# The sample rows of the first stage, projected in four column groups of TensorE beside the last prompt tile's chain

## The edit

The seventeenth turn is taken out of the shared loop body and written by itself. The 8 sample rows are loaded 16 times over, so that all 128 rows of the x tile hold them, and the turned rows can be used 32 columns at a time. Seven projections run in two rounds: F, Q, G and K each in one group of 32 columns of the array, into 32 partitions each of bank 0; V, A and W the same way into bank 1. The exponentials, the addition and the reciprocal of F, Q and G are one operation each over 96 partitions. TensorE runs the first round before the last prompt tile's fourth score product, and the second round in two halves around that tile's outputs. VectorE takes the tile's third score before its gate. The sample's forget factors and queries go through one set of four transposes (before, two sets) into a small tile that one DMA stores.

```diff
-            body(TILES, 0, past=2, more=False)
+        ROUNDS = ((ZF, ZQ, ZG, ZK), (ZV, ZA, ZW))
+        def of_group(g):
+            i = [i for r in ROUNDS for i, x in enumerate(r) if x == g][0]
+            return slice(GROUP * i, GROUP * (i + 1))
...
-                    sp.dma_start(x[0:NS, :], A["x_sample"][:, 0, :]).then_inc(x_loaded, 16)
+            sp.dma_start(x[:], A["x_sample"][:, 0, :].unsqueeze(0).broadcast_to([P // NS, NS, D])).then_inc(x_loaded, 16)
...
+            def sample_terms(r, terms):
+                for t in terms:
+                    for g in ROUNDS[r]:
+                        last = nc.tensor.matmul(z_ps[r][of_group(g), :], xT[:, 0, t, of_group(g)],
+                                                w_in[:, t, Z_COLUMN[g]:Z_COLUMN[g] + 512], start=(t == 0), stop=(t == KT - 1),
+                                                tile_position=(0, of_group(g).start))
+                if t == KT - 1:
+                    last.then_inc(z_done, 1)
+            j, v = TILES - 1, 1
+            pe.wait_ge(xT_ready, 2 * TILES + 2)
+            pe.wait_ge(av_ready, TILES)
+            sample_terms(0, range(KT))
+            product(j, 3)
+            pe.wait_ge(gate_ready, TILES)
+            sample_terms(1, range(KT // 2))
+            output(j, v, 2)
+            output(j, v, 3)
+            update(j, v)
+            sample_terms(1, range(KT // 2, KT))
+            pe.wait_ge(sample_q_ready, 1)
+            transposes(0, [sig_f[:, h * P:(h + 1) * P] for h in range(HGH)], f_turned)
+            pe.wait_ge(hn_ready, TILES)
+            transposes(2, [hn[:, h * P:(h + 1) * P] for h in range(HGH)], hn_turned)
...
+            three = slice(0, 3 * GROUP)
+            act.wait_ge(rstd_variants, 2 * TILES + 2)
+            act.wait_ge(gate_ready, TILES)
+            act.wait_ge(z_done, 7 * TILES + 1)
+            nc.scalar.activation(exp_z[three, :], z_ps[0][three, :], ACT.Exp, scale=rstd_neg[three, 0:1]).then_inc(exp_f_ready, 1)
...
+            output_squares(TILES)
+            act.wait_ge(o_mean_ready, TILES)
+            guess_rsqrt(nc, act, o_guess[:], o_mean[:], o_log_ready, TILES, o_guess_ready)
...
+            def samples():
+                j, v = TILES - 1, 1
+                dve.wait_ge(attn_ready, HGH * j + 2)
+                scores(j, 2)
+                silu_gate(j, v)
+                scores(j, 3)
...
+                nc.vector.tensor_scalar(sig_f[three, :], exp_z[three, :], 1.0, None, ALU.add).then_inc(f_steps, 1)
+                dve.wait_ge(f_steps, 2 * TILES + 1)
+                nc.vector.reciprocal(sig_f[three, :], sig_f[three, :]).then_inc(f_steps, 1)
+                output_mean(j)
+                dve.wait_ge(f_steps, 2 * TILES + 2)
+                nc.vector.scalar_tensor_tensor(sig_f[of_q, :], z_ps[0][of_q, :], rstd[of_q, 0:1], sig_f[of_q, :], ALU.mult, ALU.mult)\
+                  .then_inc(sample_q_ready, 1)
+                dve.wait_ge(q_turned, TILES)
+                nc.vector.scalar_tensor_tensor(q_nat[of_g, :], z_ps[0][of_g, :], rstd[of_g, 0:1], sig_f[of_g, :], ALU.mult, ALU.mult)\
+                  .then_inc(sample_gate_ready, 1)
+                new_state(j, v)
+                output_end(j)
...
+                nc.vector.tensor_scalar(cols[:, 1], cols[:, 2], -1.0, 1.0, ALU.mult, ALU.add).then_inc(cols_ready, 1)
+                nc.vector.tensor_copy(cols[:, 0], t_ps[0][:, :, of_q.start:of_q.start + NS]).then_inc(cols_ready, 1)
+                hn_drain(j, 2)
+                rope(TILES)
...
             turns(dve, body)
-            dve.wait_ge(rotated, 2 * TILES + 2)
-            silu_gate(TILES, 0)
+            samples()
```

More of the change, by code:

```diff
@@ L156, in project_and_hgrn @@
         ones = sb("ones1", [P, 1])
+        cols = sb("cols1", [P, 3, HGH, NS])
         hn = sb("hn", [P, HGW])
@@ L194, in project_and_hgrn @@
                              "o_rstd_ready"))
+        sample_q_ready, sample_gate_ready, cols_ready = (sem(n + "1") for n in ("sample_q_ready", "sample_gate_ready", "cols_ready"))
         SPANS = 7
@@ L216, in turns @@
         def turns(eng, body):
-            body(0, 0, past=0, more=True)
-            body(1, 1, past=1, more=True)
+            body(0, 0, past=0)
+            body(1, 1, past=1)
             with eng.Fori(0, (TILES - 2) // 2) as i:
                 for u in range(2):
-                    body(2 * i + 2 + u, u, past=2, more=True)
-            body(TILES, 0, past=2, more=False)
+                    body(2 * i + 2 + u, u, past=2)
+        ROUNDS = ((ZF, ZQ, ZG, ZK), (ZV, ZA, ZW))
+        def of_group(g):
+            i = [i for r in ROUNDS for i, x in enumerate(r) if x == g][0]
+            return slice(GROUP * i, GROUP * (i + 1))
         block = ctx.enter_context(nc.Block())
@@ L260, in store_tile, with copy_cache, body @@
                   .then_inc(akT_stored, 16)
-            def body(n, u, past, more):
+            def copy_cache(j, rows):
+                for name in ("k", "v"):
+                    src = A["cache_attn_" + name][0].rearrange("b w h e -> b w (h e)")
+                    sp.dma_start(A[f"new_{name}_sample"][:, bass.ds(j * P, rows), :], src[:, bass.ds(j * P + 1, rows), :])\
+                      .then_inc(cache_stored, 16)
+            def body(n, u, past):
                 if past:
@@ L266, in body @@
                     sp.wait_ge(squares_done, n)
-                if more:
-                    sp.dma_start(x[:], A["x_prompt"][0, bass.ds(n * P, P), :]).then_inc(x_loaded, 16)
-                else:
-                    sp.dma_start(x[0:NS, :], A["x_sample"][:, 0, :]).then_inc(x_loaded, 16)
+                sp.dma_start(x[:], A["x_prompt"][0, bass.ds(n * P, P), :]).then_inc(x_loaded, 16)
                 if past == 0:
@@ L278, in body @@
                 if past:
[L280 to L284, removed]
+                    copy_cache(n - 1, P)
                 if past == 2:
@@ L289, in _, with of_sample @@
             turns(sp, body)
-            store_tile(TILES - 1)
-            store_hgrn(TILES - 1)
+            sp.wait_ge(xT_filled, 2 * TILES)
+            sp.wait_ge(squares_done, TILES)
+            sp.dma_start(x[:], A["x_sample"][:, 0, :].unsqueeze(0).broadcast_to([P // NS, NS, D])).then_inc(x_loaded, 16)
+            copy_cache(TILES - 1, P - 1)
+            for j in range(TILES - 2, TILES):
+                store_tile(j)
+                store_hgrn(j)
             sp.wait_ge(state_ready, HGH * TILES)
             sp.dma_start(A["new_hgrn_prompt"].rearrange("h k v -> k h v"), state[:]).then_inc(state_stored, 16)
[L296 to L300, removed]
+            def of_sample(g):
+                return slice(of_group(g).start, of_group(g).start + NS)
+            sp.wait_ge(sample_gate_ready, 1)
             sp.wait_ge(av_ready, TILES + 1)
             sp.wait_ge(v_ready, TILES + 1)
+            for c, src in ((SG, q_nat[of_sample(ZG), :]), (SV, v_nat[of_sample(ZV), 0]), (SAV, av[of_sample(ZW), :])):
+                sp.dma_start(S["sample"][:, c * 512:(c + 1) * 512], src).then_inc(state_stored, 16)
+            sp.wait_ge(cols_ready, 3)
+            sp.dma_start(S["sample_cols"], cols[:]).then_inc(state_stored, 16)
             sp.wait_ge(rotated, 2 * TILES + 2)
-            sp.wait_ge(gate_ready, TILES + 1)
-            for c, src in ((SV, v_nat[0:NS, 0]), (SAQ, qk[0:NS, 0:ATW]), (SAK, qk[0:NS, ATW:]), (SAV, av[0:NS, :]),
-                           (SG, gate[0:NS, :])):
+            for c, src in ((SAQ, qk[of_sample(ZA), 0:ATW]), (SAK, qk[of_sample(ZK), ATW:])):
                 sp.dma_start(S["sample"][:, c * 512:(c + 1) * 512], src).then_inc(state_stored, 16)
-            sp.wait_ge(state_stored, 16 * 9)
+            sp.wait_ge(state_stored, 16 * 7)
             sp.wait_ge(cache_stored, 32 * TILES)
@@ L350, in output, with update, body @@
                                  start=False, stop=True).then_inc(o_done, 1)
-            def body(n, u, past, more):
+            def update(j, v):
+                pe.wait_ge(k_after_ready, j + 1)
+                pe.wait_ge(akT_ready, j + 1)
+                for h in range(HGH):
+                    last = nc.tensor.matmul(t_ps[1][:, h, :], k_after[:, h * HGD:(h + 1) * HGD],
+                                            v_nat[:, v, h * HGD:(h + 1) * HGD], start=True, stop=True)
+                last.then_inc(update_filled, 1)
+            def body(n, u, past):
                 j, v = n - 1, 1 - u
@@ L386, in body @@
                         transposes(2, [q_nat[:, h * P:(h + 1) * P] for h in range(HGH)], q_turned)
-                    if more and g == 3:
+                    if g == 3:
                         pe.wait_ge(qT_ready, n + 1)
@@ L395, in body @@
                     if g == 4:
[L396 to L399, removed]
+                        product(n, 0)
+                        pe.wait_ge(xT_ready, 2 * n + 3)
+                        transpose_x(1)
                         if past:
@@ L403, in body @@
```

(116 more changed lines are left out.)

## The program it belongs to

```python
h = rmsnorm(xp, norm_mix_g[l])          # 2048 prompt rows
hq, hk, hv, hlf, zg, aq, ak, av = mixer_inputs(h, w_in[l], lb_all[l], pos_p)
hg_o, s_fin = hgrn2_recurrence(hq, hk, hv, hlf, s0)
...
h = rmsnorm(xs, norm_mix_g[l])          # 8 sample rows
hq, hk, hv, hlf, zg, aq, ak, av = mixer_inputs(h, w_in[l], lb_all[l], pos_s)
hg_o, s_new = hgrn2_recurrence(hq, hk, hv, hlf, state_hgrn[l])
```

## The kernel as it stood

| | |
|---|---|
| median of 3 runs | 3057.31 us (3053.98 to 3064.18) |
| the profiled execution | 3060.51 us, span 3058.7 us |
| TensorE busy in the span | 2783.3 us (91%) |
| VectorE busy in the span | 1965.8 us (64%) |
| last prompt tile's second score pair done on VectorE | 1027.15 us |
| first chain of the sample tile starts on TensorE | 1028.26 us |
| last operation of the first stage on VectorE ends | 1086.81 us |
| first load of the next stage is issued | 1091.07 us |
| 1008 to 1091 us: TensorE, VectorE, ScalarE busy | 73.38, 39.75, 15.30 us of 83 |
| granted TensorE clock, 1008 to 1091 us | 0.96 of full speed |

### One profiled run, no edit

The page is one execution under the profiler, slowest core; times in us unless marked ns, Lnnn a source line. Parts: engine busy times, 40 slices in busy tenths (PEclk is TensorE's granted clock), DMA queues, the critical chain, the costliest instruction groups (busy, mean ns, idle before and its releaser), DMA issues. The chain is left out here.

```text
span 3058.7 us, 47892 instructions
## 1 busy us (share of the span) xinstructions
PE 2783.3 (91%) x17669; PEld 1485.0 (49%) x17669; DVE 1965.8 (64%) x4070; ACT 838.6 (27%) x1768; POOL 363.8 (12%) x532
## 2 busy tenths in 40 slices
PE   8999999999999959997799958999999999999960
PEld 4555555555555538886354533444444444444420
DVE  5676666766666536666588647566666656565649
ACT  2222222222222225564533321212221221212222
POOL 1121111211112000533000000000000000000023
PEclk9999999999999979998899979999999999999985
DMA  8322232222322062764765628999999999999968
GB/s 299 127 80 79 105 117 93 79 79 108 115 93 72 22 187 70 238 177 147 193 221 167 229 87 308 412 412 412 411 412 406 414 412 415 410 412 412 405 244 353
DMA packets 192903, 721.51 MB, mean 236 GB/s; under 512 B 64792, under 2 KB 100648, under 8 KB 167216
## 3 DMA queue, kind: packets, MB, share of 16 engines
q1 hardware_dynamic: 161792, 609.70, 52.1%
q0 software_dynamic: 23568, 85.34, 8.3%
q10 hardware_dynamic: 7456, 25.37, 2.3%
HBM read 615.99 MB, written 171.47 MB: 257 GB/s over the span
## 5 line engine op out<-in xcount | busy, mean ns | idle before, releaser
L364 PE MATMUL z_ps<-w_in,xT 128*128 128x512 f32 x1904 | 840.4, 595 | 2.3 <-DMA w_in<-in_w_in_dram 2.3
L364 PEld LDWEIGHTS z_ps<-w_in,xT 128*128 128x128 f32 x1904 | 354.3, 191 | 405.1 <-issue 405.1
L1950 PE MATMUL a_ps<-w_gate,xT 128*64 128x512 f32 x1024 | 455.8, 598 | 3.4 <-DVE hidden L2050 2.8
L1950 PE MATMUL a_ps<-w_up,xT 128*64 128x512 f32 x1024 | 455.8, 598 | 0.0
L2034 DVE COPY hiddenT<-h_ps 128x384 f32<-128x384 f32 x64 | 35.7, 558 | 375.4 <-PE h_ps L1968 375.4
L1950 PEld LDWEIGHTS a_ps<-w_gate,xT 128*64 128x64 f32 x1024 | 135.6, 137 | 286.8 <-issue 285.8
L1325 PE MATMUL o_ps<-w_out,catT 128*128 128x512 f32 x544 | 248.7, 612 | 6.8 <-DVE catT L1696 5.9
L1978 PE MATMUL ya_ps<-w_down,hiddenT 128*64 128x512 f32 x1024 | 235.2, 601 | 1.3 <-ACT y L1907 1.3
L1959 PE MATMUL b_ps<-w_gate,xT 128*32 128x256 f32 x2048 | 233.4, 380 | 0.0
L1959 PE MATMUL b_ps<-w_up,xT 128*32 128x256 f32 x2048 | 233.4, 380 | 0.0
L2046 DVE RECIPROCAL sig_a<-sig_a 64x512 f32<-64x512 f32 x64 | 214.1, 3345 | 2.2
(11 more groups left out here) (356 smaller groups left out, 4061.4 us busy)
## 6 DMA issues: line engine op xcount, KB each, us to landing
w_gate<-in_w_expert_gate_dram SPq DMA_DIRECT2D x64, 2048.0 KB, 9.0
w_up<-in_w_expert_up_dram SPq DMA_DIRECT2D x64, 2048.0 KB, 15.0
w_down<-in_w_expert_down_dram SPq DMA_DIRECT2D x64, 2048.0 KB, 15.9
scratch_y_slots<-y ACTq DMA_DIRECT2D x64, 384.0 KB, 10.5
scratch_y_slots<-blank POOLq DMA_DIRECT2D x6, 2688.0 KB, 15.1
w_in<-in_w_in_dram SPq DMA_DIRECT2D x7, 2048.0 KB, 17.9
scratch_att<-att_rows SPq DMA_DIRECT2D x48, 264.0 KB, 2.2
parts<-scratch_att SPq DMA_DIRECT2D x16, 792.0 KB, 6.1
```

The source lines that it names most:

```text
L364: last = nc.tensor.matmul(z_ps[(u + g) % 2][:], xT[:, u, t, :], w_in[:, t, Z_COLUMN[g]:Z_COLUMN[g] + 512], start=(t == 0), stop=(t == KT - 1))
L1950: last = nc.tensor.matmul(a_ps[k * WIDE:(k + 1) * WIDE, :], xT[:, u, c, 0:WIDE], w[:, u, c, :], start=(c == 0), stop=(c == KT - 1))
```

## Forecast, written ahead of the run

TensorE was taken as the bound at the first stage's end, with VectorE's order left after the change. The next stage would begin near 1057.5 us against 1091.07, 33.5 us less: 3057.3 - 33.5 = 3024 us, range 3015 to 3037.

## On the chip

Change in run time: -1.1%.

The kernel took 3029.26 us (median of 4 runs, 3025.09 to 3030.5) against 3060.74 us before (3053.98 to 3070.4, 4 runs): a ratio of 0.9894, with a 95% interval of 0.9868 to 0.992. The forecast was 3024 us. One execution of each kernel was traced: the spans are 3058.7 and 3023.3 us, 35.4 us apart.

A forecast was written before the change was run, and what follows sets the result against it.

The forecast's parts named there:

- TensorE was the bound and loses 34 us: End of the first stage: the sample rows' projections take 13.8 us in two rounds in place of 48 on TensorE.
- VectorE's order is what is left: After tile 15's second score, near 1027 us: VectorE's scores, gate, shared sigmoid and mean run to 1044.3, rope near 1053.
- The chain by its terms: VectorE, end of first stage: score to 1031.4 us, gate 1036.0, last score 1040.4, sigmoid and mean 1044.3, rope near 1053.
- 4.3 us from VectorE's last operation to the next load: End of the first stage: gap from 1086.81 to 1091.07 us before, added again after rope's end near 1053, giving 1057.5.
- Nothing later depends on absolute time: Stages after the first: the 33.5 us saved passes to the end, 3057.3 - 33.5 = 3024 us.
- The way to a slower kernel: Sample projections: 32-wide groups one after another (48 us), 112 weight loads exposed, 12 us more, some 3066 us; slower: 0.02.

## Looking back

### Why the prediction was right

The kernel became 1.06% faster (3029.26 us against 3060.74; ratio 0.9894, interval 0.9868 to 0.992), 31.5 us less, where 33.5 us or 1.1% had been forecast. The main cause is that TensorE runs the 32-wide column groups beside each other: the sample rows' 112 projection instructions take 14.1 us in place of 48.1. With every other part of the change kept and only the groups kept from overlapping, the kernel took the time of before: 3061.64 us against 3062.39, ratio 1.000 (0.9989 to 1.0011).

- **The time itself lies 5.3 us above the forecast of 3024 us, inside its range of 3015 to 3037.** The forecast took 33.5 us off 3057.3, the median of three runs of the kernel before; with a fourth run that median is 3060.74, and 33.5 us off it would be 3027.2. What is left, 2 us, is less than the spread of the new kernel's runs (3025.09 to 3030.5); the traced execution, in which the stage is 34.2 us shorter, is the fastest of them.
- **TensorE was the bound and loses 34 us: right.** The price was taken from a later stage, the experts, whose matmuls already ran in four column groups, four instructions in the time of one. In the trace after, 64 instructions of the first round take 7.00 us, one step of four per 0.43 us, and the total falls by 48.1 - 14.1 = 34.0 us. The notes called the Trainium skill, in "TensorE: Matmul & The Clock Gate", Part 3 on packing small matmuls, give a measured 2.38 times for three column groups of 512 columns; here, over a stream of contraction steps, three groups took 3.56 us where the same three, kept apart by two transposes of 0.26 us, took 11.17 - 0.52 = 10.65: 2.99 times. For this kernel the measurement decides.
- **VectorE's order is what is left: right.** With TensorE short, VectorE's operations, one behind the other, were to set the end. It idled 29.0 us in this stretch before and 2.5 us after. Two more reciprocals and additions on it (three pairs over 32 partitions in place of one over 96) moved the next stage's first load by 7.9 us, where their own durations are 7.5. The Trainium skill's page "TensorEngine Tiling (Array Packing)", Performance Considerations, says that after a fourfold speedup the copies out of PSUM may become the bottleneck; here the bound is indeed an engine that reads PSUM, but the operations that read it take about 8 of the 24.4 us of VectorE's chain.
- **The chain by its terms: right to about a microsecond.** The gate's end was forecast near 1036.0 and came at 1035.3, the last score near 1040.4 and 1040.1, the sigmoid and mean 1044.3 and 1043.9, rope 1053 and 1051.9, the next stage's load 1057.5 and 1056.4. About 0.5 us of these differences is an earlier start of the whole turn. One step had the wrong wait in it, and its size came out near by luck: after the mean, VectorE was to wait 3.3 to 5 us for ScalarE's first guess of the inverse root. The guess came 2.0 us after the mean, since the first of its two table loads ran at 1042.83, before the mean was there. It was hidden behind 2.6 us of VectorE's own work that the forecast had left out, the samples' query and gate products and the state.
- **4.3 us from VectorE's last operation to the next load: right in size (4.5), in part by luck.** Before, the last five stores waited for that operation, took 1.6 us to issue, and the load came 2.5 us later. After, eight stores stand in a row: the last operation's own two rows wait 1.3 us for those ahead of them, take 0.7 us, and the load comes 2.5 us later. The row begins only when the last prompt tile's turned output is ready, at 1050.58, though five of the stores behind it had their data earlier; issuing those first would free at most the 1.3 us by these rows, an estimate that no run tested.
- **Nothing later depends on absolute time: right.** From the next stage's first load to the end it is 1967.6 us before and 1966.9 after.
- **The way to a slower kernel: not met, and its price was too high.** It supposed groups one after another with each weight load exposed, 3066 us. With the groups kept apart, one instruction per 0.43 us remained, its 0.11 us weight load beside the one before it, and the kernel took the time of before, not 12 us more.
- **What the theory behind the experiments got wrong.** It held that running one group's contraction steps to the end before the next group's would undo the overlap. That undid two thirds of TensorE's gain (36.6 us in place of 14.1, of 48.1) and left a ratio of 0.9954, because TensorE starts the next group beside the last four instructions of the old one. A full-width transpose between the groups removed this, and with it the whole gain.
- **The merged operations and the new order alone bring little.** With the groups kept apart TensorE needs 51.1 us, 1.8 of it for the added transposes, and the stretch 63.3, against 48.1 and 62.8. TensorE grew by 3.0 us and the stretch by 0.5, so some 2.5 us may be the rest's, too little to be seen in the kernel's time. They are worth something only once TensorE is short: the merged sigmoid then saves 7.9 us.

### What to carry to other kernels

When a few rows go through full-width matmuls of many columns, look for independent outputs (here seven projections of the same rows), replicate the rows over the column groups and run the outputs beside each other: a step of four cost what one did. The gain counts only as far as the next engine's chain allows, so price that chain from its rows before, and merge its operations over the partitions that the groups fill, since one reciprocal over 96 partitions took as long as one over 32 (3.35 and 3.34 us). Interleave the groups step by step: in the order group by group the same instructions took 36.6 us in place of 14.1. Then look at what follows the next engine, here the row of stores.

### What the runs showed of the hardware that was not expected

- TensorE begins the matmuls of another column group before older ones of the current group have started. When each group of 32 columns ran all its steps before the next group, nearly four instructions ran beside the four before them at each change of group, 1.6 us saved per change; three such changes made a round of 64 instructions 22.5 us long in place of 27.5. Part 3 of the Trainium skill's "TensorE: Matmul & The Clock Gate" says that matmuls start and end strictly in program order; the 22.5 us can't be had that way: instructions of one group start 0.43 us apart, so in order only the first instruction of a group could run beside the last of the one before, and the round would take 26.2 us. This is worked out from starts; the records don't say which instruction of a pair belongs to which group. A full-width instruction between two groups ended it (7.0 us for each 16 again).
- Four weight loads into four column groups take 0.13 us together, not four times the 0.11 us that one takes alone (in the run with each group's steps in a row), in the new kernel's trace of the weight loads:

```profile
1028.68 0.13 PEld L446 LDWEIGHTS z_ps<-w_in,xT 128*32 128x32 f32 x4 [0.30 <-issue]
1029.11 0.13 PEld L446 LDWEIGHTS z_ps<-w_in,xT 128*32 128x32 f32 x4 [0.30 <-issue]
```

One set of four follows the other after 0.43 us, so the loads hide behind the matmuls with room to spare.
